# First stage of a fused decoder layer: half-chunk splits, scale columns behind the raw columns, two small products moved

## The chip, the cores and the metric

One NeuronCore of a Trainium2 chip runs the whole layer in one launch. The metric is the device time of one execution in microseconds, lower is better. Five engines work side by side: TensorE (PE; PEld is its weight load), VectorE (DVE), ScalarE (ACT), GpSimd (POOL) and SyncE (SP), which here only issues transfers. They wait for each other by semaphores.

## The reference

The layer has 256 tokens of width 1024. In float32:

- `ada = silu(c) @ w_ada + b_ada` gives six rows of 1024: shift1, scale1, gate1, shift2, scale2, gate2.
- `h = x * (1 + scale1) + shift1`, then `proj = h @ w_in`, whose columns are split among an attention branch (q, k, v), a gated recurrence (q, f, i, g) and two branch gates.
- The two branches are projected and mixed: `mixed = sigmoid(ga) * (ya @ w_branch_a) + sigmoid(gb) * (yb @ w_branch_b)`.
- `x = layer_norm(alpha * x + gate1 * (mixed @ w_out))`, then a second sub-layer that scores 128 x 128 experts for each token, takes 16 per head and sums their outputs, with its own scale, shift, gate and layer norm.

## The kernel before, in words

Every large product is computed at three times its plain cost: both operands are split into a high part (`hi`, rounded by ScalarE's copy) and a low part (`lo`, VectorE's subtraction raw - hi), and TensorE adds hi*hi, hi*lo and lo*hi (`three`).

The work has stages: a first stage over six column blocks of w_in (f, q and i of the recurrence; `FIRST = 6`, `FW = 1536` columns), then blocks 6 to 33 (attention, gates, branch projections, `WOUT` = 26 to 29, the queries `WQ`), then 128 pieces of the expert table u and 128 of v.

**The first stage** goes over the model dimension in `KC = 8` chunks of 128. Chunk c needs three loads from SP, in three rotating slots (`CHUNK_SLOTS = 3`): `ada1` (shift columns and scale columns of w_ada, 512 KB each, one transfer of 1 MB for chunks 1 to 6 and two of 512 KB for chunks 0 and 7), `xT` (128 KB) and `raw1` (768 KB). SP issues them in that order per chunk (`load_ada1`, `load_x`, `load_raw1`). Before it may refill a slot of `ada1`, the modulation three chunks earlier must be done (`mod1_ready`); before it refills `raw1`, the low part three chunks earlier must be done (`lo1_ready`).

For each chunk VectorE runs, in this order: `h_lo(c)` (the low part of the activations, written to `a_lo`, line 1250), then `modulation(c+1)` (two multiply-and-sum passes over 1024 columns against `sc_row`, line 1243: the shift columns, then the scale columns), then `split_lo1(c+1)` (the low part of the weights, 1536 columns, line 1226). Chunk 0 alone has its low part in two halves of 768 (`split_lo1_half`, line 1233). ScalarE runs `a_hi(c)` and `xT(c)` (line 601, both need the modulation of chunk c), then the high part of chunk c+1 (`split_hi1`, line 563). TensorE waits for the low part of the weights and for `a_lo` of its chunk, then runs four blocks (`first_block`) and two row tiles (`first_rows`), and reports `chunk_used`.

**The start**: SP first loads `c_col`; ScalarE issues `lb_raw` and `b_cols` on its own queue, loads a table and computes the sigmoid of c; VectorE forms `sc_col` (line 1253). TensorE runs small products to stay busy (`keep(6)`), spreads `sc_col` over a row (line 942), ScalarE copies it to `sc_row`, and VectorE starts the modulation of chunk 0.

**The products for gate1**: `acc` holds the terms of gate1 by partition. Two products with a matrix of ones (`ones_pp`, line 1046) sum them into px[0] and px[1]. They stand in `after(b)` for b = `WOUT - 1`, between the last branch block and the first block of w_out. `gt1_done` is awaited by GpSimd (which then clears `keys`, line 516, and issues two more clears of `gates_spill`) and, one block later, by VectorE (lines 1407 and 1408). In the first block of w_out (`rows_piece`, `late=True`, second piece) TensorE waits after six of its matmuls for `m_lo_ready` 4, the low part of the last quarter of the mixed activations (VectorE, line 1398).

## Time and profile before

| | |
|---|---|
| median of the runs shown | 1017.04 us (1016.25 to 1017.32, 3 runs) |
| the profiled execution, its own time | 1016.39 us |
| its span | 1014.6 us |
| TensorE busy | 998.4 us (98%) |
| weight loads busy | 920.8 us (91%) |
| VectorE busy | 773.9 us (76%) |
| ScalarE busy | 506.5 us (50%) |
| GpSimd busy | 323.3 us (32%) |

The profile and all rows come from the one profiled execution; its time is 1.8 us more than its span, which is what lies outside the first and last instruction. Busy shares are means over the whole span: the first stage, where this change acts most, is about 50 us of it and has another balance. In a row of the timeline the first number is the start and the second the duration in us; a row with a bracket had idle time before it, and the bracket says how much and what ended it.

### The profile page before, as it was taken

The page shows a single profiled execution, that of the slowest core. Times are in us where ns is not written, and L with a number is a line of the kernel's source. Part 1 is how long each engine was busy: PE and PEld are TensorE (multiplying, and loading weights), DVE is VectorE, ACT ScalarE, POOL GpSimd, SP SyncE. Part 2 cuts the span into 40 slices and gives each one's busy share as a digit, 9 for nine tenths or more (in the row PEclk, how much of TensorE's full clock was granted, in tenths as well). Part 3 has the DMA queues.
Part 4 walks back from the last instruction along what each step waited for, and adds up shares of the span by engine and source line. Part 5 has one row for each costly group of instructions (what it writes and reads, how often), then busy time and mean ns, then how long its engine had stood idle before and what let it go on. Part 6 is the DMA issues. An engine that isn't in the chain of part 4 may idle for free.

```text
span 1014.6 us, 17813 instructions
## 1 busy us (share of the span) xinstructions
PE 998.4 (98%) x6803; PEld 920.8 (91%) x6803; DVE 773.9 (76%) x1580; ACT 506.5 (50%) x730; POOL 323.3 (32%) x206
## 2 busy tenths in 40 slices
PE   8999999999999999999999999999999999999996
PEld 8899889999999999999999999988888888888885
DVE  6979887883998798886678788766665867777666
ACT  4676556455444544445443443454554554454443
POOL 1001000112776678786778867000010000000002
PEclk9999999999999999999999999999999999999999
DMA  9989858776555687777666766677678788887761
GB/s 358 369 286 378 291 195 302 258 222 219 181 176 182 163 192 187 185 187 177 161 153 146 160 147 146 185 217 221 217 238 310 228 253 259 266 265 228 222 206 48
DMA packets 96852, 222.78 MB, mean 220 GB/s; under 512 B 27520, under 2 KB 45952, under 8 KB 96000
## 3 DMA queue, kind: packets, MB, share of 16 engines
q1 hardware_dynamic: 74336, 207.93, 63.4%
q0 software_dynamic: 22144, 13.71, 8.9%
q8 instruction: 54, 0.88, 0.3%
q14 instruction: 30, 0.25, 0.1%
q10 hardware_dynamic: 288, 0.01, 0.0%
HBM read 211.06 MB, written 10.55 MB: 218 GB/s over the span
## 4 chain that ended last, share of the span: by engine, by line
PE 88%; DVE 5%; DMA 2%; ACT 2%; issue 1%; POOL 1%; POOLq 0%; ACTq 0%; DVEq 0%
PE px L1148 33%; PE pw L842 16%; PE pw L843 16%; PE pw L844 16%; PE px L1124 3%; DMA raw<-in_w 2%; DVE w_lo L1204 1%; PE px L1093 1%; DVE lo L1226 1%; DVE ada L1243 0%; ACT hi L563 0%; PE px L1027 0%; ACT w_hi L563 0%; PE px L1010 0%; ACT h2f L734 0%
## 5 line engine op out<-in xcount | busy, mean ns | idle before, releaser
L563 ACT ACTIVATE w_hi<-raw 128x1024 fp32r<-128x1024 f32 x312 | 328.7, 1057 | 314.6 <-PE px L1148 151.7
L1204 DVE TENSOR_TENSOR w_lo<-raw,w_hi 128x1024 fp32r<-128x1024 f32 x285 | 347.3, 1225 | 134.1 <-ACT w_hi L563 131.7
L842 PE MATMUL pw<-a_hi,w_hi 128*128 128x256 f32 x1280 | 366.8, 287 | 0.3 <-DVE a_lo L1454 0.3
L844 PE MATMUL pw<-a_hi,w_lo 128*128 128x256 f32 x1280 | 362.1, 283 | 0.0
L843 PE MATMUL pw<-a_lo,w_hi 128*128 128x256 f32 x1280 | 362.1, 283 | 0.0
L536 POOL DMA_INDIRECT gates_spill<-gate,place x128 | 228.7, 1787 | 82.5 <-issue 47.2
L842 PEld LDWEIGHTS pw<-a_hi,w_hi 128*128 128x128 f32 x1280 | 245.4, 192 | 2.0 <-issue 1.2
L843 PEld LDWEIGHTS pw<-a_lo,w_hi 128*128 128x128 f32 x1280 | 245.5, 192 | 0.2
L844 PEld LDWEIGHTS pw<-a_hi,w_lo 128*128 128x128 f32 x1280 | 245.4, 192 | 0.0
L1148 PE MATMUL px<-w_hi,ws_hi 128*128 128x512 f32 x512 | 159.6, 390 | 0.2 <-DVE ws_lo L1653 0.2
L1148 PE MATMUL px<-w_lo,ws_hi 128*128 128x512 f32 x512 | 159.0, 389 | 0.0
L1148 PE MATMUL px<-w_hi,ws_lo 128*128 128x512 f32 x512 | 158.9, 389 | 0.0
L1148 PEld LDWEIGHTS px<-w_hi,ws_hi 128*128 128x128 f32 x512 | 95.8, 188 | 21.3 <-DVE w_lo L1204 1.0
L1148 PEld LDWEIGHTS px<-w_hi,ws_lo 128*128 128x128 f32 x512 | 96.1, 188 | 20.0
L1148 PEld LDWEIGHTS px<-w_lo,ws_hi 128*128 128x128 f32 x512 | 96.1, 188 | 20.0
L808 ACT ACTIVATE W<-pw 128x512 f32<-128x512 f32 (+11 forms) x64 | 35.5, 555 | 118.6 <-PE pw L844 118.6
L553 POOL TENSOR_TENSOR z<-z,ln_g 128x512 f32<-128x512 f32 x2 | 2.5, 1272 | 247.9 <-ACT z L830 247.9
L469 POOL TENSOR_TENSOR w_lo<-raw,w_hi 128x1024 fp32r<-128x1024 f32 x26 | 62.4, 2405 | 33.2 <-ACT w_hi L563 32.8
L563 ACT ACTIVATE ws_hi<-W 128x256 fp32r<-128x256 f32 x128 | 51.0, 401 | 4.8 <-DVE W L1646 4.7
L1653 DVE TENSOR_TENSOR ws_lo<-W,ws_hi 128x256 fp32r<-128x256 f32 x128 | 53.3, 419 | 0.0
L1646 DVE TENSOR_TENSOR W<-W,g_row 128x128 f32<-128x128 f32 x128 | 36.3, 286 | 18.2 <-DMA g_row<-gates_spill 18.1
L502 POOL DMA_DIRECT2D gates_spill<-zero x16 | 11.8, 748 | 109.6 <-DVE w_lo L1204 109.6
(349 smaller groups left out, 1119.6 us busy)
## 6 DMA issues: line engine op xcount, KB each, us to landing
raw<-in_u SPq DMA_DIRECT2D x128, 512.0 KB, 4.4
raw<-in_v SPq DMA_DIRECT2D x128, 512.0 KB, 4.8
raw<-in_ws SPq DMA_DIRECT2D x56, 512.0 KB, 6.5
ada<-in_ada SPq DMA_DIRECT2D x20, 512.0 KB, 7.7
ada<-in_w_ada SPq DMA_DIRECT2D x16, 512.0 KB, 7.2
gates_spill<-zero POOLq DMA_DIRECT2D x16, 512.0 KB, 7.3
g_row<-gates_spill SPq DMA_DIRECT2D x128, 64.0 KB, 4.6
ada<-in_ada SPq DMA_DIRECT2D x6, 1024.0 KB, 10.4
```

The costliest lines, as they stand in the source:

```text
L469: nc.gpsimd.tensor_tensor(w_lo[:, m % RING], raw[:, m % RING], w_hi[:, m % RING].bitcast(F32), ALU.subtract) \
L536: nc.gpsimd.indirect_dma_start(gates_d, bass.IndirectOffsetOnAxis(ap=place[:, h, k:k + 1], axis=0), gate[0][:, h, k:k + 1], None, compute_ ...
L563: return nc.scalar.activation(out, in_, ACT.Copy, **kw)
L808: last = nc.scalar.activation(W[:, 2 * g:2 * g + 2, 0:left], src[:, :, 0:left], ACT.Gelu)
L842: nc.tensor.matmul(out, lh, rh, start=start and x == 0, stop=False)
L843: nc.tensor.matmul(out, lh, rl, start=False, stop=False)
L844: last = nc.tensor.matmul(out, ll, rh, start=False, stop=stop and x == len(pairs) - 1)
L1124: last = nc.tensor.matmul(px[n % 4][:, y * P:(y + 1) * P], oh_i[n % 2][:, y], oh_j[n % 2][:, y], start=True, stop=True)
L1148: last = nc.tensor.matmul(px[2 * t + half][:, :], l[:, v % RING, q], r[:, half * 512:(half + 1) * 512], start=v == 0 and x == 0, stop=v == ...
L1204: v.tensor_tensor(w_lo[:, m % RING], raw[:, m % RING], w_hi[:, m % RING].bitcast(F32), ALU.subtract).then_inc(lo_ready, 1)
L1646: v.tensor_tensor(W[:, r, 0:P], W[:, r, 0:P], g_row[:, r % RING], ALU.mult).then_inc(w_gated, 1)
L1653: v.tensor_tensor(ws_lo[:, r % RING], W[:, r], ws_hi[:, r % RING].bitcast(F32), ALU.subtract).then_inc(wsplit_lo, 1)
```

## The change

It has four parts. First, the weights of every chunk are split in halves of 768 columns, high part and low part both; VectorE's order becomes `split_lo1(c, 0)`, `h_lo(c)`, `split_lo1(c, 1)`, `modulation(c+1)`, and TensorE starts a chunk when the first half and `a_lo` are there and waits for the second half before its fourth block. Second, the shift columns and the scale columns of every chunk are separate transfers, and SP issues the scale columns behind the chunk's raw columns (for chunk 0 they stay where they were). Third, the two products for gate1 run inside the first block of w_out, ahead of its wait for `m_lo_ready` 4. Fourth, `c_col` is loaded by ScalarE's queue, ahead of `lb_raw`, and no longer by SP's.

```diff
@@ -279,11 +279,10 @@
         piece_used = sem("piece_used")
         act_took, dve_took = sem("act_took"), sem("dve_took")
         c_landed, small_landed, norm_landed = sem("c_landed"), sem("small_landed"), sem("norm_landed")
-        ada1_head_landed = sem("ada1_head_landed")
         x_chunk_landed = [sem(f"x_chunk_landed{c}") for c in range(KC)]
         raw1_head_landed = sem("raw1_head_landed")
         ada1_landed = [sem(f"ada1_landed{s}") for s in range(CHUNK_SLOTS)]
-        ada1_end_landed = sem("ada1_end_landed")
+        scale_landed = [sem(f"scale_landed{s}") for s in range(CHUNK_SLOTS)]
         raw1_landed = [sem(f"raw1_landed{s}") for s in range(CHUNK_SLOTS)]
         hi1_ready, lo1_ready, mod1_ready, h_hi_ready, h_lo_ready, chunk_used, first_done = (sem(s) for s in (
             "hi1_ready", "lo1_ready", "mod1_ready", "h_hi_ready", "h_lo_ready", "chunk_used", "first_done"))
@@ -366,16 +365,18 @@
                 s = c % CHUNK_SLOTS
                 if c >= CHUNK_SLOTS:
                     sp.wait_ge(mod1_ready, c - CHUNK_SLOTS + 1)
-                if 0 < c < KC - 1:
-                    sp.dma_start(ada1[s][:, :, :], ada1_d[c]).then_inc(ada1_landed[s], 16)
-                else:
-                    sp.dma_start(ada1[s][:, 0], ada1_d[c][:, 0]).then_inc(ada1_landed[s], 16)
-                    sp.dma_start(ada1[s][:, 1], ada1_d[c][:, 1]).then_inc(ada1_end_landed if c else ada1_head_landed, 16)
+                sp.dma_start(ada1[s][:, 0], ada1_d[c][:, 0]).then_inc(ada1_landed[s], 16)
+                if c == 0:
+                    load_scale(0)
+
+            def load_scale(c):
+                s = c % CHUNK_SLOTS
+                sp.dma_start(ada1[s][:, 1], ada1_d[c][:, 1]).then_inc(scale_landed[s], 16)
 
             def load_raw1(c):
                 s = c % CHUNK_SLOTS
                 if c >= CHUNK_SLOTS:
-                    sp.wait_ge(lo1_ready, c - CHUNK_SLOTS + 2)
+                    sp.wait_ge(lo1_ready, 2 * (c - CHUNK_SLOTS) + 2)
                 sp.dma_start(raw1[s][:, :], w1_d[c]).then_inc(raw1_landed[s], 16)
 
             def load_x(c):
@@ -388,7 +389,6 @@
                 src = w_ada_d[t * P:(t + 1) * P, 0:ADA_W] if t < KC else ada3_d[c][:, s]
                 sp.dma_start(ada[:, t % ADA_SLOTS], src).then_inc(ada_landed[t % ADA_SLOTS], 16)
 
-            sp.dma_start(c_col[:, :], c_d).then_inc(c_landed, 16)
             load_ada1(0)
             sp.dma_start(raw1[0][:, 0:FW // 2], w1_d[0][:, 0:FW // 2]).then_inc(raw1_landed[0], 16)
             load_x(0)
@@ -397,6 +397,7 @@
                 load_ada1(c)
                 load_x(c)
                 load_raw1(c)
+                load_scale(c)
             load_block(FIRST)
             load_block(FIRST + 1)
             for t in ada_at(FIRST) + ada_at(FIRST + 1):
@@ -575,6 +576,7 @@
                 act.wait_ge(piece_used, used(WQ + r))
                 copy(qpT[:, 2 * r:2 * r + 2], pw[r % 2][:, :].rearrange("p (c t) -> p c t", c=2)).then_inc(act_took, 1)
 
+            act.dma_start(c_col[:, :], c_d).then_inc(c_landed, 16)
             act.dma_start(lb_raw[:, :], lb_d).then_inc(lb_landed, 16)
             act.dma_start(b_cols[:, :], b_cols_d).then_inc(small_landed, 16)
             act.wait_ge(c_landed, 16)
@@ -587,7 +589,9 @@
                 act.wait_ge(raw1_landed[c % CHUNK_SLOTS], 16 * (c // CHUNK_SLOTS + 1))
                 if c >= 2:
                     act.wait_ge(chunk_used, c - 1)
-                copy(hi1[c % 2][:, :], raw1[c % CHUNK_SLOTS][:, :]).then_inc(hi1_ready, 1)
+                for h in range(2):
+                    q = slice(h * FW // 2, (h + 1) * FW // 2)
+                    copy(hi1[c % 2][:, q], raw1[c % CHUNK_SLOTS][:, q]).then_inc(hi1_ready, 1)
 
             for half in range(2):
                 act.wait_ge(sc_row_done, half + 1)
@@ -867,6 +871,15 @@
                                   for k in range(chunks)])
                 last.then_inc(piece_used, 1)
 
+            def gt1_products():
+
+                pe.wait_ge(ada_done, ADA_TILES)
+                pe.wait_ge(pT_ready, HEADS)
+                for half in range(2):
+                    last = nc.tensor.matmul(px[half][:, :], ones_pp[:, :], acc[:, half * 512:(half + 1) * 512],
+                                            start=True, stop=True)
+                last.then_inc(gt1_done, 1)
+
             def rows_piece(b, h, x_hi, x_lo, late=False):
 
                 hi, lo = (w.rearrange("p (k c) -> p k c", k=KC // 2) for w in weights(2 * (b - FIRST) + h))
@@ -874,6 +887,7 @@
                     q = slice(t * P, (t + 1) * P)
                     for ks in (range(2), range(2, 4)):
                         if late and t == 0 and ks[0]:
+                            gt1_products()
                             pe.wait_ge(m_lo_ready, 4)
                         last = three(pw[b % 2][:, t * T:(t + 1) * T],
                                      [(x_hi[:, 4 * h + k, q], x_lo[:, 4 * h + k, q], hi[:, k], lo[:, k]) for k in ks],
@@ -945,11 +959,11 @@
                     last.then_inc(sc_row_done, 1)
             keep(20, px[3])
             for c in range(KC):
-                pe.wait_ge(lo1_ready, c + 2 if c else 1)
+                pe.wait_ge(lo1_ready, 2 * c + 1)
                 pe.wait_ge(h_lo_ready, c + 1)
                 for b in range(HI):
-                    if c == 0 and b == HI - 1:
-                        pe.wait_ge(lo1_ready, 2)
+                    if b == HI - 1:
+                        pe.wait_ge(lo1_ready, 2 * c + 2)
                     first_block(b, c)
                 for t in range(TT):
                     last = first_rows(t, c)
@@ -1039,13 +1053,6 @@
                             last = nc.tensor.transpose(dst[:, c * P:(c + 1) * P], o_nat[:, t, c * P:(c + 1) * P], ident[:, :])
                         last.then_inc(ybT_done, 1)
 
-                if b == WOUT - 1:
-                    pe.wait_ge(ada_done, ADA_TILES)
-                    pe.wait_ge(pT_ready, HEADS)
-                    for half in range(2):
-                        last = nc.tensor.matmul(px[half][:, :], ones_pp[:, :], acc[:, half * 512:(half + 1) * 512],
-                                                start=True, stop=True)
-                    last.then_inc(gt1_done, 1)
             for b in range(FIRST, NA):
                 for h in range(2):
                     m = 2 * (b - FIRST) + h
@@ -1218,27 +1225,22 @@
                     ins = v.scalar_tensor_tensor(acc[:, :], w, sc_col[:, t:t + 1], acc[:, :], ALU.mult, ALU.add)
                 ins.then_inc(ada_done, 1)
 
-            def split_lo1(c):
-
-                dve.wait_ge(hi1_ready, c + 2)
+            def split_lo1(c, h):
+
+                q = slice(h * FW // 2, (h + 1) * FW // 2)
+                dve.wait_ge(hi1_ready, 2 * c + h + 1)
                 if c >= 2:
                     dve.wait_ge(chunk_used, c - 1)
-                v.tensor_tensor(lo1[c % 2][:, :], raw1[c % CHUNK_SLOTS][:, :], hi1[c % 2][:, :].bitcast(F32), ALU.subtract) \
+                v.tensor_tensor(lo1[c % 2][:, q], raw1[c % CHUNK_SLOTS][:, q], hi1[c % 2][:, q].bitcast(F32), ALU.subtract) \
                     .then_inc(lo1_ready, 1)
-
-            def split_lo1_half(h):
-
-                q = slice(h * FW // 2, (h + 1) * FW // 2)
-                dve.wait_ge(hi1_ready, h + 1)
-                v.tensor_tensor(lo1[0][:, q], raw1[0][:, q], hi1[0][:, q].bitcast(F32), ALU.subtract).then_inc(lo1_ready, 1)
 
             def modulation(c):
 
                 w = ada1[c % CHUNK_SLOTS]
                 dve.wait_ge(ada1_landed[c % CHUNK_SLOTS], 16 * (c // CHUNK_SLOTS + 1))
                 for s in range(2):
-                    if s and c in (0, KC - 1):
-                        dve.wait_ge(ada1_end_landed if c else ada1_head_landed, 16)
+                    if s:
+                        dve.wait_ge(scale_landed[c % CHUNK_SLOTS], 16 * (c // CHUNK_SLOTS + 1))
                     x = 2 * c + s
                     ins = v.tensor_tensor_reduce(w[:, s], w[:, s], sc_row[:, :], 1.0, b_cols[:, x:x + 1], ALU.mult, ALU.add,
                                                  mod1[:, x:x + 1])
@@ -1266,14 +1268,13 @@
             dve.wait_ge(b_cols_ready, 1)
             dve.wait_ge(sc_row_ready, 2)
             modulation(0)
-            split_lo1_half(0)
+            split_lo1(0, 0)
             for c in range(KC):
                 h_lo(c)
-                if c == 0:
-                    split_lo1_half(1)
+                split_lo1(c, 1)
                 if c + 1 < KC:
                     modulation(c + 1)
-                    split_lo1(c + 1)
+                    split_lo1(c + 1, 0)
 
             for b in range(FIRST, NA):
 
```

## Rows read from the trace of the kernel before

**Rows 1.** Waits of TensorE over the whole span: total us, times, longest
```profile
PE pw L842 <- DVE a_lo L1250: 3.4, 6, 1.2
PE pw L842 <- DVE m_lo L1398: 0.9, 1, 0.9
```

**Rows 2.** Windows: length, busy PE, PEld, DVE, ACT, POOL, clock, DMA share, GB/s
```profile
35.00:40.00 5.00, 4.76 (x34) 4.18 (x33) 4.77 (x8) 2.70 (x4) 0.00 (x0) 1.00 1.02 406
```

**Rows 3.** Timeline of the last chunk and of one raw landing (start, duration)
```profile
24.67 1.49 ACT L563 ACTIVATE hi<-raw 128x1536 fp32r<-128x1536 f32 x1 [2.36 <-DMA raw<-in_w]
...
43.52 1.28 DVE L1243 CUSTOM_DVE_ANT_0 ada<-ada,sc_row,b_cols 128x1024 f32<-128x1024 f32 x1
43.67 1.49 ACT L563 ACTIVATE hi<-raw 128x1536 fp32r<-128x1536 f32 x1 [2.41 <-DMA raw<-in_w]
...
46.87 0.42 DVE L1250 TENSOR_TENSOR a_lo<-xT,a_hi 128x256 fp32r<-128x256 f32 x1
47.43 0.36 PE L842 MATMUL pw<-a_hi,hi 128*128 128x256 f32 x1 [0.38 <-DVE a_lo L1250]
```

**Rows 4.** Timeline of VectorE, chunk 0, which is already in halves
```profile
10.09 1.28 DVE L1243 CUSTOM_DVE_ANT_0 ada<-ada,sc_row,b_cols 128x1024 f32<-128x1024 f32 x1
11.30 0.95 DVE L1233 TENSOR_TENSOR lo<-raw,hi 128x768 fp32r<-128x768 f32 x1
12.60 0.42 DVE L1250 TENSOR_TENSOR a_lo<-xT,a_hi 128x256 fp32r<-128x256 f32 x1 [0.35 <-ACT xT L601]
13.34 0.96 DVE L1233 TENSOR_TENSOR lo<-raw,hi 128x768 fp32r<-128x768 f32 x1 [0.31 <-ACT hi L563]
14.21 1.28 DVE L1243 CUSTOM_DVE_ANT_0 ada<-ada,sc_row,b_cols 128x1024 f32<-128x1024 f32 x1
```

**Rows 5.** Timeline of VectorE, from chunk 1 to chunk 2
```profile
15.42 1.28 DVE L1243 CUSTOM_DVE_ANT_0 ada<-ada,sc_row,b_cols 128x1024 f32<-128x1024 f32 x1
...
18.29 0.42 DVE L1250 TENSOR_TENSOR a_lo<-xT,a_hi 128x256 fp32r<-128x256 f32 x1
18.63 1.28 DVE L1243 CUSTOM_DVE_ANT_0 ada<-ada,sc_row,b_cols 128x1024 f32<-128x1024 f32 x1
...
19.83 1.28 DVE L1243 CUSTOM_DVE_ANT_0 ada<-ada,sc_row,b_cols 128x1024 f32<-128x1024 f32 x1
```

**Rows 6.** Timeline of SyncE's queue at the start
```profile
0.80 0.39 SPq L391 DMA_DIRECT2D c_col<-in_c  x1
1.25 0.41 SPq L372 DMA_DIRECT2D ada<-in_ada  x1
```

**Rows 7.** Timeline of the start: the product c*sigmoid(c) and who takes it
```profile
3.25 0.17 DVE L1253 TENSOR_TENSOR sc_col<-c_col,c_sig 128x8 f32<-128x8 f32 x1 [3.25 <-ACT c_sig L581]
...
4.73 1.91 PE L942 MATMUL pw<-ident,sc_col 128*128 128x128 f32 x8
```

**Rows 8.** Transfers from 60 to 100 us, all in packets under 8 KB
```profile
DMA packets 3761, 13.67 MB, mean 342 GB/s; under 512 B 431, under 2 KB 431, under 8 KB 3758
```

**Rows 9.** Timeline of TensorE, gate1's products and the first block of w_out
```profile
194.95 1.88 PE L1046 MATMUL px<-acc,ones_pp 128*128 128x512 f32 x4
...
196.79 0.28 PE L843 MATMUL pw<-w_lo,m_hi 128*128 128x256 f32 x1
...
200.14 0.28 PE L844 MATMUL pw<-w_hi,m_lo 128*128 128x256 f32 x1
201.28 0.39 PE L842 MATMUL pw<-w_hi,m_hi 128*128 128x256 f32 x1 [0.86 <-DVE m_lo L1398]
```

**Rows 10.** Timeline of the other engines around the same wait
```profile
196.90 1.81 POOL L516 MEMSET keys<- 128x2048 f32 x1 [24.00 <-PE px L1046]
...
199.01 0.69 DVE L1394 TENSOR_TENSOR mix<-br_a,br_b 128x512 f32<-128x512 f32 x1
...
200.53 0.69 DVE L1398 TENSOR_TENSOR m_lo<-mix,m_hi 128x512 fp32r<-128x512 f32 x1 [0.83 <-ACT m_hi L563]
...
202.40 0.68 DVE L1407 TENSOR_TENSOR gt<-px,gt 128x512 f32<-128x512 f32 x1
```

## The prediction, made before the changed kernel was run

> **What bounds the kernel now.** I read the page first: TensorE is busy for 98% of the span and carries most of the chain that ended last, so a change is worth only what it moves TensorE's work. Next come TensorE's own waits over the whole span [rows 1]. Two of the places that this change touches stand out there: 3.4 us in six waits for `a_lo` (line 1250), all in the first stage, and 0.9 us in one wait for `m_lo` (line 1398), in the first block of w_out. None of the other waits is over 0.7 us but for the 2.0 us before the first matmul. So between the first stage and w_out, and from there on, TensorE runs without a gap that counts, and a shift of TensorE at the end of the first stage should reach the end of the kernel unchanged.
>
> In the first stage the windows show that the transfers are saturated (DMA share 1.02, 406 GB/s) and, what matters for this change, that VectorE is nearly so: 4.77 us busy of 5.00 [rows 2]. The timeline of the last chunk shows what ends last now [rows 3]: its raw columns land at 43.67 us, ScalarE waited 2.41 us for them, then come the high part, the low part and `a_lo`, and TensorE starts the chunk at 47.43, which is 3.76 us after the landing. TensorE's end of the stage hangs on this start.
>
> **First stage in half chunks.** The trace has the new order of VectorE once already, in chunk 0 [rows 4], so its pace can be read. Count from the start of the second (scale) pass of the modulation:
>
> - 10.09 to 11.30: 1.21 us until the first half of the low part starts.
> - 10.09 to 12.60: 2.51 us until `a_lo` starts. The half low part was done by then; `a_lo` waited 0.35 us for ScalarE's two activations, which can't start before the modulation is complete. In the order of before, this time is covered by the full low part of 1536 columns; a half is too short to cover it.
> - `a_lo` to the next instruction: 0.34 us (18.29 to 18.63) [rows 5].
> - second half of the low part to the next modulation: 0.87 us (13.34 to 14.21) [rows 4].
> - shift pass to scale pass: 1.20 us (18.63 to 19.83) [rows 5].
>
> The sum is 2.51 + 0.34 + 0.87 + 1.20 = 4.92 us for one chunk on VectorE. Before, the same round without waits takes 19.83 - 15.42 = 4.41 us [rows 5]. The extra 0.51 us is the gap of about 0.43 us in front of `a_lo` and one more instruction's own cost. Before, VectorE was 0.2 to 0.4 us per chunk faster than the transfers (5.00 less 4.77, or 4.84 less 4.41) and so waited for them; now it needs 4.92 us, a little more than a chunk of 1.97 MB takes at 406 GB/s, which is 4.84 us [rows 2]. **VectorE becomes the bound of the stage.**
>
> The order up to the scale pass of chunk 1 is the same in both kernels, so that pass stays at 15.42 [rows 5]. The scale pass of chunk 7 is six rounds later: 15.42 + 6 x 4.92 = 44.94 us. From it to `a_lo` are 2.51 us [rows 4], from `a_lo` to TensorE 0.56 us (46.87 to 47.43) [rows 3]: TensorE starts the last chunk at 48.01, against 47.43. That is **0.58 us later**. The second half of the low part, ready 0.34 + 0.95 us after `a_lo` starts, is needed only at TensorE's fourth block, 18 matmuls of 0.12 us behind the start, about 2.7 us after `a_lo`; it is covered by 1.4 us.
>
> Splitting ScalarE's high part adds one instruction per chunk. ScalarE was busy for 2.70 us of 5.00 [rows 2] and the raw columns now land earlier, so this is hidden; if it were not, it would cost at most what VectorE's split shows, about 0.1 us per chunk.
>
> **Scale columns behind the raw columns.** No byte is added. The last chunk's raw columns land one 512 KB transfer earlier (0.52 MB at 406 GB/s is 1.3 us), its scale columns where the raw ones landed before, at about 43.67 less the 0.45 us of the next paragraph, 43.2 us. From a scale landing to TensorE are 2.51 + 0.56 = 3.07 us against 3.76 us behind a raw landing, and that is what the reordering could bring. It brings it only where VectorE is waiting for the landing. By the sum above VectorE gets there at 44.94, 1.7 us after it. So I cost the reordering at nothing, with -1.1 us as its best end (43.2 + 3.07 = 46.3 against 47.43). Six more transfers are issued, each some 0.45 us of SP's time; SP waits for slots most of the stage. The refill of `raw1` waits for both halves three chunks back, 0.9 us or so later than now in the last chunks, while some 10 us of transfers stand in the queue: hidden, and if not, it is the third rival.
>
> **c by ScalarE's queue.** SP's first large transfer is issued at 0.80 instead of 1.25 us [rows 6], so that the whole saturated stream can be 0.45 us earlier. With VectorE as the bound this isn't seen. ScalarE has one more issue, about 0.4 us, ahead of its table load; `sc_col`, at 3.25, moves to about 3.7, and TensorE takes it at 4.73 [rows 7], when its filler products end. The cost is nothing; without that cover it would be 0.4 us, at most.
>
> **The products for gate1 in a wait.** They take TensorE from 194.95 to 196.67, one matmul pitch of 0.12 before the matmul at 196.79: 1.72 us [rows 9]. Then thirty matmuls run until 200.14, and TensorE waits until 201.28. After the change the thirty start at 194.95 and end at 198.55, the products fill 198.55 to 200.27, and TensorE waits for `m_lo` again. That write is at 200.53 to 201.22 [rows 10]. Its chain goes back through ScalarE's `m_hi` to VectorE's mix at 199.01, 4 us behind the last branch matmul: VectorE is working off its queue, and nothing in that queue hangs on gate1's products. So TensorE goes on at 201.28 as before: **gain 0**, bounds 0 and -1.72 us. What waits for `gt1_done`: VectorE at 202.40, 2.1 us after the products' new end, and GpSimd's clearing of `keys`, which moves from 196.90 to about 200.4 [rows 10] with two clears of `gates_spill` behind it. The clears then fall among w_out's raw loads, of which none is among TensorE's waits now [rows 1]; I take nothing, and 0.5 us as the bad end, half of the gap that is left at the `m_lo` wait.
>
> **The sum.** 0.58 + 0 + 0 + 0 = +0.6 us on the profiled execution of 1016.39: 1017.0. The median of the runs is 0.65 us above the profiled execution, so the forecast on that scale is 1017.6 us, no change that can be told.
>
> **The rivals.**
>
> *Transfers stay the bound, and the reordering pays.* If VectorE's round is 4.7 us or less, say because ScalarE's activations come earlier, TensorE starts the last chunk at 46.3: -1.1 us, 1015.9. For it: the transfer share is 1.02 now and the margin of the forecast is only 4.92 against 4.84. Against it: the 2.51 us to `a_lo` are a chain of two engines that nothing in the change shortens.
>
> *Gate1's products pay.* If `m_lo` comes as early as TensorE would have it, up to 1.72 us are won there: with the 0.6 us lost in front it gives 1017.6 - 1.7 = 1015.9. Against it: the chain on VectorE [rows 10]. With both of these rivals at once the time is 1017.0 (the median of before) - 1.1 - 1.7 = 1014.2, and that is faster by more than 0.2%.
>
> *The transfers get slower, and the stage with them.* Six transfers of 1 MB become twelve of 512 KB, and their 8 KB packets become 4 KB ones. From 60 to 100 us, where all large transfers are of that kind, the mean was 342 GB/s [rows 8]. If the 1.05 MB of each of the chunks 1 to 6 ran at 342 instead of 406 GB/s, each chunk would take 3.07 - 2.58 = 0.49 us more, 2.9 us in six; the last scale columns would land at 43.2 + 2.9 = 46.1, TensorE start at 49.2, +1.8 us: 1018.8. It decides only from a landing later than 44.94. Against it: in that window the queue wasn't always full, so 342 is a lower bound. The Trainium skill speaks for this rival (DMA: Bandwidth & Descriptors, Bandwidth: batch to at least 1 MiB for 75% of peak, with 341 GB/s measured for 1 MB); by that figure the sum would be this rival's 1018.8. The trace disagrees for the kernel before: with many transfers in flight its stream of 128 KB to 1 MB transfers runs at 406 GB/s [rows 2].
>
> **How the numbers follow.** A change under 0.2%, 2.0 us, is about what a measurement of this kernel can't tell from none. Forecast 0.58 (own range 1017.0 to 1018.3); transfers as the bound 0.20; gate1's products alone 0.08; both 0.04; slower transfers 0.08, a quarter of it beyond 1019.1; something unseen on the slow side 0.02. Faster by over 0.2% takes both gains at once, or one of them with an unseen one: 0.05. Slower by over 0.2%: 0.04. Within: 0.91. The range from 1015.6 to 1018.9 leaves out the double gain and the worse part of the slow side.
>
> **What would show it.** Right: VectorE's scale passes 4.9 us apart without waits for a transfer, an idle gap of 0.4 us before each `a_lo`, the last chunk on TensorE at 48.0; the products for gate1 at about 199 us and a wait for `m_lo` of an us behind them. Wrong: scale passes that start on a landing (first or third rival), or a wait for `m_lo` gone.

## The result: 1018.44 us against 1016.87 us, no change that counts, but 1 us more than forecast

The changed kernel takes 1018.44 us (median of 20 runs, 1016.99 to 1019.28), the kernel before 1016.87 us (20 runs beside them, 1015.89 to 1017.82): ratio 1.0014 [1.0008, 1.0020], 1.57 us slower, which is within 0.2%. The forecast was 1017.6 us, 0.6 us slower than the 1017.04 us of the three runs known then. The measured time is inside the wide range, 1015.6 to 1018.9, and just outside the forecast's own one, 1017.0 to 1018.3. The profiled execution of after takes 1018.42 us, its span is 1016.6 us.

The page's first part and TensorE's waits (total us, times, longest) of the changed kernel, which answer to [rows 1]:

```profile
PE 998.8 (98%) x6803; PEld 920.6 (91%) x6803; DVE 775.2 (76%) x1587; ACT 506.9 (50%) x737; POOL 325.5 (32%) x206
...
PE pw L846 <- DVE a_lo L1252: 4.0, 8, 0.8
PE pw L846 <- DVE m_lo L1399: 0.8, 1, 0.8
...
PE pw L956 <- DVE sc_col L1255: 0.4, 1, 0.4
```

`a_lo` now holds TensorE up eight times instead of six, 4.0 us instead of 3.4. The wait for `m_lo` is there as before. The last line is new: TensorE waits 0.4 us for `sc_col`, before the first stage has begun.

The last round of the first stage on VectorE, and TensorE's last chunk (start, duration), which answer to [rows 3, 4]:

```profile
40.73 1.28 DVE L1245 CUSTOM_DVE_ANT_0 ada<-ada,sc_row,b_cols 128x1024 f32<-128x1024 f32 x1
...
43.24 0.42 DVE L1252 TENSOR_TENSOR a_lo<-xT,a_hi 128x256 fp32r<-128x256 f32 x1 [0.35 <-ACT xT L605]
...
45.66 1.28 DVE L1245 CUSTOM_DVE_ANT_0 ada<-ada,sc_row,b_cols 128x1024 f32<-128x1024 f32 x1
...
48.17 0.42 DVE L1252 TENSOR_TENSOR a_lo<-xT,a_hi 128x256 fp32r<-128x256 f32 x1 [0.35 <-ACT xT L605]
48.74 0.36 PE L846 MATMUL pw<-a_hi,hi 128*128 128x256 f32 x1 [0.44 <-DVE a_lo L1252]
```

One round is 45.66 - 40.73 = 4.93 us, with the gap of 0.35 us in front of `a_lo` and with no wait for a transfer. All six rounds are alike: (45.66 - 16.09) / 6 = 4.93. TensorE starts the last chunk at 48.74 instead of 47.43, 1.31 us later.

How the shift of TensorE grows along the span, in the two profiled executions:

| mark | before | after | difference |
| --- | --- | --- | --- |
| first scale pass of VectorE | 10.09 | 10.76 | +0.67 |
| scale pass of chunk 1 | 15.42 | 16.09 | +0.67 |
| TensorE's last chunk | 47.43 | 48.74 | +1.31 |
| the matmul behind the `m_lo` wait | 201.28 | 202.59 | +1.31 |
| the first one-hot product (`oh_j`) behind the w_q and u products | 603.55 | 604.87 | +1.32 |
| the last matmul | 1006.17 | 1008.18 | +2.01 |

The table splits the 2.0 us into three: 0.67 before the change's halves have any effect, 0.64 from the halves (0.58 was forecast), and 0.69 in the last 400 us, where the two kernels have the same code. The last is within the scatter of single executions: from the same mark to the last matmul, before takes 402.62 us, after 403.31 and in its second profile 402.93, the other experiments 402.18 to 403.38. The timed medians differ by 1.57 us.

The start of the changed kernel, which answers to [rows 6, 7]:

```profile
0.80 0.41 ACTq L579 DMA_DIRECT2D c_col<-in_c  x1
0.80 0.39 SPq L368 DMA_DIRECT2D ada<-in_ada  x1
...
4.92 0.21 ACT L583 ACTIVATE c_sig<-c_col 128x8 f32<-128x8 f32 x1 [1.44 <-DMA c_col<-in_c]
5.16 0.17 DVE L1255 TENSOR_TENSOR sc_col<-c_col,c_sig 128x8 f32<-128x8 f32 x1 [5.16 <-ACT c_sig L583]
5.38 2.08 PE L956 MATMUL pw<-ident,sc_col 128*128 128x128 f32 x8 [0.45 <-DVE sc_col L1255]
...
10.76 1.28 DVE L1245 CUSTOM_DVE_ANT_0 ada<-ada,sc_row,b_cols 128x1024 f32<-128x1024 f32 x1
```

c is issued at 0.80 us, the same as before, but the sigmoid that waits for it starts at 4.92: 4.1 us after the issue. Before, `sc_col` was there at 3.25. So TensorE, which took `sc_col` at 4.73 [rows 7], now starts at 5.38, and VectorE's stage starts later by about as much. That is the first thing to test.

### The profile page after: what moved, and what is told of

Read it like the earlier page. It is cut to its first block, busy times and chain, and to the rows that moved or that the text cites. A ratio compares the mean times of both kernels' runs of the same rounds, so it can differ in the third digit from the quotient of the medians.

```text
span 1016.6 us, 17839 instructions
## 1 busy us (share of the span) xinstructions
PE 998.8 (98%) x6803; PEld 920.6 (91%) x6803; DVE 775.2 (76%) x1587; ACT 506.9 (50%) x737; POOL 325.5 (32%) x206
## 4 chain that ended last, share of the span: by engine, by line
PE 84%; DVE 8%; DMA 3%; ACT 3%; issue 2%; POOL 0%; POOLq 0%; SPq 0%; ACTq 0%; DVEq 0%
PE px L1155 29%; PE pw L846 16%; PE pw L847 16%; PE pw L848 16%; PE px L1131 3%; DMA g_row<-gates_spill 2%; DVE w_lo L1211 2%; DVE ada L1245 2%; PE px L1100 1%; ACT a_hi L605 0%; ACT w_hi L564 0%; DVE lo L1234 0%; DMA c_col<-in_c 0%; ACT xT L605 0%; PE px L1041 0%
## 5 line engine op out<-in xcount | busy, mean ns | idle before, releaser
L537 POOL DMA_INDIRECT gates_spill<-gate,place x128 | 231.0, 1804 | 82.1 <-issue 43.7
```

The costliest lines, as they stand in the source:

```text
L537: nc.gpsimd.indirect_dma_start(gates_d, bass.IndirectOffsetOnAxis(ap=place[:, h, k:k + 1], axis=0), gate[0][:, h, k:k + 1], None, compute_ ...
```

## Experiments

All kernels compute everything the reference asks for. Besides each ratio I give the start of TensorE's last chunk in the profiled execution (before: 47.43, after: 48.74), since what lies behind it hardly depends on the change. The theory was: VectorE's round of 4.93 us is the bound, and a late c adds to it. The rivals: the queue of ScalarE is slow in itself; the transfers are the bound after all.

### c back on SyncE's queue

```
-            act.dma_start(c_col[:, :], c_d).then_inc(c_landed, 16)
+            sp.dma_start(c_col[:, :], c_d).then_inc(c_landed, 16)   # ahead of load_ada1(0)
```

> The changed kernel with one part undone: c_col is loaded first by SP's queue again. Theory (the late landing of c costs 0.67 us at the start, and since VectorE's rounds of 4.92 us bound the first stage, all of it reaches the end): the first scale pass back at 10.1 us, the last chunk's first matmul at 48.05 instead of 48.73, total 0.7 us under the changed kernel, 0.6 to 0.9 us over the kernel before. Rival (the stage is bound by transfers, so the start doesn't matter): the last chunk starts at 48.7 or, since the stream starts 0.45 us later, at 49.2.

Measured: 1017.64 against 1016.78 us, 1.0008 [0.9999, 1.0017]. From its trace:

```profile
4.73 1.46 PE L956 MATMUL pw<-ident,sc_col 128*128 128x128 f32 x8
6.02 1.06 PE L956 MATMUL px<-ident,sc_col 128*128 128x128 f32 x8
...
14.74 1.28 DVE L1245 CUSTOM_DVE_ANT_0 ada<-ada,sc_row,b_cols 128x1024 f32<-128x1024 f32 x1 [0.27 <-DMA ada<-in_ada]
...
20.10 1.28 DVE L1245 CUSTOM_DVE_ANT_0 ada<-ada,sc_row,b_cols 128x1024 f32<-128x1024 f32 x1 [0.35 <-DMA ada<-in_ada]
...
47.82 0.36 PE L846 MATMUL pw<-a_hi,hi 128*128 128x256 f32 x1 [0.43 <-DVE a_lo L1252]
```

`sc_col` is back at 3.26 and TensorE's wait is gone. The first scale pass starts at 9.06 (10.1 was expected), 1.7 us earlier than in after; 0.65 us of that are c's, by the start of TensorE's products (4.73 against 5.38), the rest is that these products ran faster in this execution. But the scale passes of chunks 1 and 2 then wait for their landings (0.27 and 0.35 us), and of the 1.7 us 0.92 are left at the last chunk. A start earlier than the transfers allow is not paid out.

### The large loads held back instead, c still on ScalarE's queue

```
-            act.dma_start(lb_raw[:, :], lb_d).then_inc(lb_landed, 16)
+            sp.dma_start(lb_raw[:, :], lb_d).then_inc(lb_landed, 16)   # ahead of load_ada1(0)
```

> The changed kernel, but SP issues the small load of lb_raw first (4 KB) in place of ScalarE's queue, so SP's large loads start at 1.25 us as before, while c stays on ScalarE's queue, issued at 0.80. Theory A (c was late because its small packets stand among the large transfers that SP now starts at 0.80): c lands at about 2.5 us and sc_col is written at about 3.6, first scale pass at 10.1. Theory B (ScalarE's queue is slow by itself): c lands at 4.9 as in the changed kernel, sc_col at 5.1, first scale pass at 10.8.

Measured: 1017.71 against 1016.78 us, 1.0007 [0.9998, 1.0017]; last chunk at 48.20.

```profile
0.80 0.39 SPq L392 DMA_DIRECT2D lb_raw<-in_lb  x1
0.80 0.41 ACTq L580 DMA_DIRECT2D c_col<-in_c  x1
1.25 0.41 SPq L368 DMA_DIRECT2D ada<-in_ada  x1
3.02 0.21 ACT L583 ACTIVATE c_sig<-c_col 128x8 f32<-128x8 f32 x1
```

c is issued by ScalarE at 0.80 as in after, and the sigmoid starts at 3.02 with no wait for it. What differs on the queues is that the small `lb_raw` has changed places, and that by this the first large transfer comes 0.45 us later. So ScalarE's queue is not slow: c was late because it stood among large transfers. The Trainium skill (DMA: Bandwidth & Descriptors, Issuing engines are not separate DMA queues) says that transfers started by different engines run on the same sixteen DMA engines and interleave there; the trace agrees, with 4.1 us to c's landing beside a large load that is issued in the same moment, and at most 2.2 us ahead of it.

### Part 2 alone: the scale columns behind the raw columns

```
-                if 0 < c < KC - 1:
-                    sp.dma_start(ada1[s][:, :, :], ada1_d[c]).then_inc(ada1_landed[s], 16)
+                sp.dma_start(ada1[s][:, 0], ada1_d[c][:, 0]).then_inc(ada1_landed[s], 16)
...
                 load_raw1(c)
+                load_scale(c)
```

> The kernel before with part two alone: shift and scale columns as separate transfers, the scale columns behind the raw columns, the low part still whole. Theory (the transfers aren't slowed, and VectorE's round of 4.41 us leaves them the bound): the last scale columns land at 43.7, TensorE starts the last chunk 1.21 + 1.67 + 0.56 = 3.44 us after that, at 47.1 to 47.2, 0.2 to 0.3 us before the 47.43 of before; total within 0.5 us of before. Rival (4 KB packets and 512 KB transfers are slower): landing at 45 to 46.6, start at 48.5 to 50, total 1 to 2.5 us over.

Measured: 1017.86 against 1016.78 us, 1.0010 [1.0001, 1.0019]; last chunk at 48.16 where 47.1 to 47.2 was expected. A miss.

```profile
44.72 1.28 DVE L1245 CUSTOM_DVE_ANT_0 ada<-ada,sc_row,b_cols 128x1024 f32<-128x1024 f32 x1 [1.10 <-DMA ada<-in_ada]
48.16 0.36 PE L844 MATMUL pw<-a_hi,hi 128*128 128x256 f32 x1 [1.11 <-DVE a_lo L1252]
```

Here VectorE is not the bound, and its scale passes follow the landings: 4.83 us apart up to chunk 6, then 5.60 to the last one, which waits 1.10 us for a landing at 44.7. The last landing of the stage was 43.67 before [rows 3]. The bytes are the same, and they take 1 us longer.

### Is it the order or the size?

The loads stay in the old order (modulation columns, x, raw), but those of the modulation are two transfers of 512 KB.

```
-                if 0 < c < KC - 1:
-                    sp.dma_start(ada1[s][:, :, :], ada1_d[c]).then_inc(ada1_landed[s], 16)
-                else:
...
+                sp.dma_start(ada1[s][:, 0], ada1_d[c][:, 0]).then_inc(ada1_landed[s], 16)
+                sp.dma_start(ada1[s][:, 1], ada1_d[c][:, 1]).then_inc(scale_landed[s], 16)
```

> The kernel before with shift and scale columns as two transfers of 512 KB in every chunk, but in the old order, both ahead of x and raw. It tells why the stage's last bytes land 1 us later in every kernel with the new loads (44.3 to 45.0 against 43.7 to 43.9). Theory size (4 KB packets, more transfers): the last raw columns land at 44.6 to 44.9 and the last chunk starts at 48.4. Theory order (the last transfer of the stage now shares the queue with the pieces behind it, or other effects of the place): 43.7 to 43.9 and 47.4.

Measured: 1017.53 against 1016.55 us, 1.0009 [1.0000, 1.0018].

```profile
44.47 1.49 ACT L559 ACTIVATE hi<-raw 128x1536 fp32r<-128x1536 f32 x1 [2.52 <-DMA raw<-in_w]
...
48.23 0.36 PE L838 MATMUL pw<-a_hi,hi 128*128 128x256 f32 x1 [0.50 <-DVE a_lo L1246]
```

The new order isn't needed for the late landing: with it undone, the last landing is still at 44.47 instead of 43.67 and the last chunk at 48.23. What is left of part 2 in this kernel is the size, six transfers of 1 MB that became twelve of 512 KB with 4 KB packets (which of the two it is, packets or transfers, wasn't separated). A chunk then takes 4.82 us of the stream, against 4.6 to 4.8 before. Over 40 us of the stage (length, busy PE, PEld, DVE, ACT, POOL, clock, DMA share, GB/s), before and then this kernel:

```profile
5.00:45.00 40.00, 36.90 (x256) 33.39 (x256) 34.62 (x52) 20.26 (x25) 0.13 (x2) 1.00 1.02 411
5.00:45.00 40.00, 36.21 (x251) 32.62 (x251) 34.20 (x51) 19.23 (x25) 0.01 (x1) 1.00 1.03 404
```

With the order changed too (part 2 alone) it is 405 GB/s. The stream isn't emptier but slower, by some 1.5%, which is an estimated 0.6 to 0.7 us in 40. The Trainium skill (DMA: Bandwidth & Descriptors, Bandwidth) has the rule to batch transfers to a mebibyte or more; the trace agrees in the direction, with these 1.5% here.

That the order costs nothing isn't shown. In the eight profiles with the scale columns last, the last of them landed 5.1 to 5.8 us behind those of chunk 6 in seven, and 4.8 us behind in one, the second profile of after; in the six with the raw columns last, the last of these landed 4.9 to 5.1 us behind the ones before. So the order may add some tenths at the very end.

### Part 1 alone: the halves

```
-                copy(hi1[c % 2][:, :], raw1[c % CHUNK_SLOTS][:, :]).then_inc(hi1_ready, 1)
+                for h in range(2):
+                    q = slice(h * FW // 2, (h + 1) * FW // 2)
+                    copy(hi1[c % 2][:, q], raw1[c % CHUNK_SLOTS][:, q]).then_inc(hi1_ready, 1)
```

(with the low part and TensorE's waits in halves, as in the change)

> The kernel before with part one alone: every chunk in halves, loads in the order of before, c on SP, gate1's products where they were. Theory (VectorE's order sets the round): scale passes 4.92 us apart, a gap of 0.35 us before each a_lo, the last chunk on TensorE at 48.0 to 48.1, total 0.6 us over before. Rival (what slowed the stage was the new transfer order, not the halves): rounds of 4.8 us set by landings, the last chunk at 47.0 (43.67 + 0.8 + 0.9 + 0.9 + 0.6), total 0.4 us under before.

Measured: 1017.02 against 1016.78 us, 1.0002 [0.9993, 1.0011].

```profile
39.80 1.28 DVE L1240 CUSTOM_DVE_ANT_0 ada<-ada,sc_row,b_cols 128x1024 f32<-128x1024 f32 x1
...
42.31 0.42 DVE L1247 TENSOR_TENSOR a_lo<-xT,a_hi 128x256 fp32r<-128x256 f32 x1 [0.35 <-ACT xT L603]
...
44.73 1.28 DVE L1240 CUSTOM_DVE_ANT_0 ada<-ada,sc_row,b_cols 128x1024 f32<-128x1024 f32 x1
```

The rounds are 4.93 us and there is the gap of 0.35 us before `a_lo`, without part 2 and with c on time. The last chunk starts at 47.81, and would at 48.06 if the first scale pass were at before's 10.09 instead of 9.84; 48.01 was forecast.

### Part 4 alone: c by ScalarE's queue

```
-            sp.dma_start(c_col[:, :], c_d).then_inc(c_landed, 16)
+            act.dma_start(c_col[:, :], c_d).then_inc(c_landed, 16)   # ahead of lb_raw
```

> The kernel before with part four alone: c_col by ScalarE's queue. Theory (c lands late, but here the transfers bound the stage, which start 0.45 us earlier): first scale pass at 10.8 instead of 10.1, yet the last raw columns land at about 43.2 and the last chunk starts at about 47.0; total 0.3 to 0.5 us under before. Rival (the late start is paid here too): the last chunk at 48.1, total 0.7 us over before.

Measured: 1016.86 against 1016.59 us, 1.0002 [0.9993, 1.0011]; last chunk at 47.63 where 47.0 was expected. A miss.

```profile
5.19 0.21 ACT L581 ACTIVATE c_sig<-c_col 128x8 f32<-128x8 f32 x1 [1.70 <-DMA c_col<-in_c]
...
43.87 1.49 ACT L562 ACTIVATE hi<-raw 128x1536 fp32r<-128x1536 f32 x1 [2.64 <-DMA raw<-in_w]
47.63 0.36 PE L842 MATMUL pw<-a_hi,hi 128*128 128x256 f32 x1 [0.61 <-DVE a_lo L1250]
```

Two readings. c is late here too, with the old sizes and order: 5.19 less 0.80 is 4.4 us, and TensorE waits for `sc_col` until 5.65 instead of 4.73. And the last raw columns, though the large stream is issued 0.45 us earlier, land no earlier: 43.87 against 43.67, where 43.2 was expected. What the edit was to bring isn't there even where the landings are the bound (the five profiles with these loads as before lie between 43.67 and 43.99). The late c costs nothing that can be measured here: in this execution TensorE's products ran fast, so that the first scale pass came at 10.11 after all, and VectorE waits for landings in this kernel, which set the last chunk anyway.

### Part 3 alone: the products for gate1

```
+                            gt1_products()
                             pe.wait_ge(m_lo_ready, 4)
```

> The kernel before with part three alone: gate1's products ahead of the wait for the last quarter of m_lo. Theory (VectorE's queue sets m_lo): the matmul behind the wait starts at 201.3 as before, the products take 1.7 us of what was TensorE's work before and the rest of the gap, 0.9 us, stays; total the same within 0.2 us. Rival (TensorE's order sets m_lo): it starts at 199.6, total 1.7 us under before.

Measured: 1016.96 against 1016.59 us, 1.0004 [0.9995, 1.0013].

```profile
198.68 1.88 PE L875 MATMUL px<-acc,ones_pp 128*128 128x512 f32 x4
...
201.40 0.39 PE L842 MATMUL pw<-w_hi,m_hi 128*128 128x256 f32 x1 [0.85 <-DVE m_lo L1401]
```

The products now stand in the wait, and the wait behind them still ends when it ended: from the start of the last chunk to the matmul behind it are 201.40 - 47.56 = 153.84 us, as before (201.28 - 47.43 = 153.85) and as in after (202.59 - 48.74 = 153.85). The gain is 0.

### A cut at 1024 columns instead of 768

If the gap in front of `a_lo` is what makes the halves cost, a longer first part covers it. Added to the first experiment's kernel:

```
+def part(c, h):
+    cut = 256 * HI if c else FW // 2
+    return slice(cut, FW) if h else slice(0, cut)
```

> The kernel of e1_c_on_sp with another cut: chunks 1 to 7 are split at 1024 columns, not 768, so that the first part (1.14 us) fills VectorE's gap before a_lo and the second (512 columns) takes 0.6 us. TensorE waits for the second part ahead of its two row tiles. Theory (the gap is what makes VectorE the bound): VectorE's round is 2.51 + 0.34 + 0.60 + 1.20 = 4.65 us, under the transfers' 4.8, so the last scale columns' landing at 43.7 decides; the last chunk starts at 46.75 to 46.9, total 0.5 to 0.7 us under before. Rival (VectorE bound for another reason, or transfers slower): the last chunk at 48 or later, total as e1.

Measured: 1017.34 against 1016.59 us, 1.0007 [0.9998, 1.0016]; last chunk at 47.46 where 46.75 to 46.9 was expected.

```profile
41.73 0.42 DVE L1260 TENSOR_TENSOR a_lo<-xT,a_hi 128x256 fp32r<-128x256 f32 x1
...
44.38 1.28 DVE L1253 CUSTOM_DVE_ANT_0 ada<-ada,sc_row,b_cols 128x1024 f32<-128x1024 f32 x1 [0.42 <-DMA ada<-in_ada]
47.46 0.36 PE L852 MATMUL pw<-a_hi,hi 128*128 128x256 f32 x1 [0.68 <-DVE a_lo L1260]
```

The gap is gone, and VectorE waits for landings again (scale passes 4.82 us apart, the last one 0.42 us late). What was expected and isn't there is the landing: 44.3 instead of 43.7. With a faster VectorE the small transfers are the bound.

### m_lo earlier

VectorE writes the first low part of w_out's second block ahead of the mix of the last branch piece; `m_lo` comes behind both. In this kernel, built on the last one, it is written behind the mix.

```
-                    split_lo(2 * (b - FIRST))
+                    if e != BRANCH + 3:
+                        split_lo(2 * (b - FIRST))
...
-                    if r < 3:
-                        split_lo(2 * (b - FIRST) + 1)
+                    split_lo(2 * (b - FIRST) + (r < 3))
```

> The kernel of e7_cut_1024, and in the block that makes the last quarter of m_lo VectorE runs the first low part of that block (1.14 us) behind the mix, in its wait for ScalarE's m_hi, instead of ahead of br_b. Theory (VectorE's queue sets the wait in w_out): m_lo about 0.8 us earlier, TensorE's gap behind gate1's products shrinks from 0.9 to about 0.1 us, total 0.8 us under e7, 1.3 to 1.5 us under before. Rival (something else sets it): the gap stays at 0.9 us and the total is that of e7.

Measured: 1016.46 against 1016.59 us, 1.0000 [0.9991, 1.0009]; 0.88 us less than the last kernel, as expected, but only 0.13 us under before, where 1.3 to 1.5 us were expected.

```profile
198.45 0.69 DVE L1404 TENSOR_TENSOR mix<-br_a,br_b 128x512 f32<-128x512 f32 x1
199.18 1.23 DVE L1219 TENSOR_TENSOR w_lo<-raw,w_hi 128x1024 fp32r<-128x1024 f32 x1
200.32 0.68 DVE L1407 TENSOR_TENSOR m_lo<-mix,m_hi 128x512 fp32r<-128x512 f32 x1
201.06 0.39 PE L852 MATMUL pw<-w_hi,m_hi 128*128 128x256 f32 x1
```

TensorE's gap is gone. The low part covers the time in which ScalarE makes `m_hi`, and the path from the last chunk to w_q is 181.47 us instead of 182.28: 0.81 us, the whole gap. The gain that part 3 aimed at lay on VectorE's queue, not on TensorE's. The total missed its mark because the last chunk starts at 48.00 in this profile, behind a landing at 44.9.

### What is good in all of it, on the kernel before

The halves with the cut at 1024 and `m_lo` earlier; loads, c and gate1's products as before.

> The kernel before (transfers, their order, c and gate1's products as before) with every chunk from 1 on cut at 1024 columns and with the first low part of w_out's second block moved behind the mix. Theory: VectorE's round of 4.65 us stays under the transfers, the last raw columns land at 43.7; from there ScalarE needs 1.6 us for both high parts and 1.1 us for its activations, a_lo at 46.3, TensorE at 46.9 instead of 47.43; and the wait in w_out is 0.8 us shorter, as in e8: total 1.2 to 1.4 us under before. Rival (the cut costs as much as it brings, as in e7): the last chunk at 47.4 and total 0.7 to 0.8 us under.

Measured: 1015.63 (1014.80 to 1016.57) against 1016.55 us, 0.9989 [0.9980, 0.9998]. It beats both kernels, by 0.9 us and 2.5 us; 1.2 to 1.4 us under before were expected, and the last chunk at 46.9.

```profile
43.99 1.58 ACT L569 ACTIVATE hi<-raw 128x1024 fp32r<-128x1024 f32 x2 [2.38 <-DMA raw<-in_w]
47.16 0.36 PE L850 MATMUL pw<-a_hi,hi 128*128 128x256 f32 x1 [0.45 <-DVE a_lo L1255]
...
200.20 0.39 PE L850 MATMUL pw<-w_hi,m_hi 128*128 128x256 f32 x1
```

The landing is at 43.99, TensorE's last chunk 3.17 us behind it instead of 3.76 [rows 3], and w_out's gap is gone: 201.28 - 200.20 = 1.08 us earlier.

### After and the first experiment once more

The first experiment had moved c and 0.8 us, with intervals wider than that. Both were timed again, unchanged.

> The changed kernel once more, for a second profile and beside e11 on one chip. Theory (c lands late every time, at 4.9 to 5.2 us, because of the large transfers around it, and what follows moves by a few tenths with the moment at which TensorE's products get fast): sc_col at 5.2 to 5.4, first scale pass 10.1 to 10.8, rounds of 4.93 us, total 0.4 to 0.8 us over e11. Rival (the late first scale pass of the first profile was only scatter of the start): no difference to e11 within 0.3 us.

> The kernel of e1_c_on_sp once more (the changed kernel with c_col first on SP's queue). Theory: sc_col at 3.3, first scale pass anywhere in 9.0 to 10.2, rounds of 4.93 us, last chunk 34.7 us plus 3.08 behind the first scale pass; total 0.4 to 0.8 us under e10. Rival: as e10 within 0.3 us.

Measured: after 1018.10 against 1016.55 us, 1.0014 [1.0005, 1.0023]; with c on SyncE 1017.75, 1.0012 [1.0002, 1.0021]. In the profiles the last chunk is at 49.25 and 48.00. The profiles repeat the first pair: in after, `sc_col` is late again and TensorE waits 0.57 us for it. The first scale pass of after came at 11.27, later than the 10.1 to 10.8 expected. The medians show less of it than the profiles do: they differ by 0.35 us, just under the 0.4 to 0.8 expected, and can't be told from the rival's 0.3.

What the kernels say together (us; last chunk as the difference of the profiles, the total as the difference of the medians; where `m_lo` is early, the total has 0.81 us less in it):

| kernel | first scale pass | last chunk | total |
| --- | --- | --- | --- |
| after, twice | 10.76, 11.27 | +1.31, +1.82 | +1.57, +1.55 |
| c back on SyncE, twice | 9.06, 10.04 | +0.39, +0.57 | +0.86, +1.20 |
| c on ScalarE, large loads later | 10.22 | +0.77 | +0.93 |
| halves alone | 9.84 | +0.38 | +0.24 |
| order alone | 9.79 | +0.73 | +1.08 |
| split in place | 10.01 | +0.80 | +0.98 |
| c alone | 10.11 | +0.20 | +0.27 |
| gate1 alone | 9.49 | +0.13 | +0.37 |
| cut at 1024 | 9.18 | +0.03 | +0.75 |
| and m_lo earlier | 9.56 | +0.57 | -0.13 |
| the combined one | 10.17 | -0.27 | -0.92 |

## Why the prediction held on the halves and on gate1's products, and failed on c and on a landing

**VectorE becomes the bound of the stage: right, in size too.** 4.92 us a round were forecast, 4.93 measured, in after and with the halves alone. From after's own scale pass of chunk 1, 16.09, the forecast's 6 x 4.92 + 2.51 + 0.56 gives 48.68; TensorE started at 48.74.

**Gate1's products, gain 0: right.** Forecast relative to the last chunk: products at 198.55, a wait of an us behind them, the wait's end where it was. In after, 1.31 us later as a whole:

```profile
199.87 1.88 PE L879 MATMUL px<-acc,ones_pp 128*128 128x512 f32 x4
201.81 1.81 POOL L517 MEMSET keys<- 128x2048 f32 x1 [27.60 <-PE px L879]
201.84 0.69 DVE L1399 TENSOR_TENSOR m_lo<-mix,m_hi 128x512 fp32r<-128x512 f32 x1 [0.82 <-ACT m_hi L564]
202.59 0.39 PE L846 MATMUL pw<-w_hi,m_hi 128*128 128x256 f32 x1 [0.85 <-DVE m_lo L1399]
203.72 0.68 DVE L1408 TENSOR_TENSOR gt<-px,gt 128x512 f32<-128x512 f32 x1
```

The products start at 199.87 (198.56 without the shift); `m_lo` comes on VectorE's time [rows 10]. GpSimd's clear of `keys` moved behind them without a shift of TensorE (+1.31 in front of it, +1.32 at 604.87), and VectorE's `gt` at 203.72 is 1.32 us later, like everything else. Both rivals in which the products pay fall.

**The scale columns behind the raw columns, cost 0: right in after, but with a wrong landing time.** The last scale columns were to land at 43.2, 1.7 us before VectorE gets to them. In the two profiles of after they were issued at 35.09 and 35.59 and landed 9.7 and 8.2 us later, at 44.8 and 43.8:

```profile
DMA to landing us min/median/max: 9.7/9.7/9.7
DMA to landing us min/median/max: 8.2/8.2/8.2
```

VectorE got to them at 45.66 and 46.17, so the margin was 0.9 us in the first. Two terms failed: the size of a transfer does matter in a full stream (third rival, thought to need a landing later than 44.94), and the 0.45 us of the next step didn't reach the last landing. The third rival's mechanism is real, at 0.8 us with the size alone and 1.0 us with the order too, instead of the 2.9 us worked out from [rows 8]. In after it is hidden behind VectorE's round; without the halves (part 2 alone), or with a faster VectorE (cut at 1024), it is the bound. The first rival, "the reordering pays", falls twice: VectorE's round was 4.93 us, and the landing at 43.2 that it counts on wasn't there either.

**c by ScalarE's queue, cost 0 and at most 0.4 us: wrong.** `sc_col` was to move from 3.25 to 3.7 and stay under TensorE's filler products until 4.73. I counted the issue and not what the transfer meets: it was the same 0.45 us that lets the large loads go first, or in the same moment, that holds c up. `sc_col` came at 5.16 and 5.29. Where VectorE has no slack, such a delay of its start stays to the last chunk (16.09 to 48.74 in after, without one wait for a transfer), and it was the halves that had taken the slack. That the two parts cost more together than alone follows from these rows; the two of them without the rest were not run.

The size can be read where TensorE takes `sc_col`: at 4.72 or 4.73 in the eleven profiles with c on time, at 5.38 and 5.51 in after's two, at 5.65 in that of c alone.

```profile
5.65 1.16 PE L942 MATMUL pw<-ident,sc_col 128*128 128x128 f32 x8 [0.71 <-DVE sc_col L1253]
```

That is 0.65, 0.78 and 0.92 us for c. From there to the first scale pass are 5.38 us in after and 5.36 before, so in this pair 0.65 of the 0.67 us are c's. Elsewhere this stretch scatters (5.76 in after's second profile, 4.46 in c alone, 4.33 in the first profile with c on SyncE). So the first scale pass is at 10.7 in the mean of the three profiles with a late c and at 9.8 in the eleven others, 0.9 us; in the medians, after is at +1.57 and +1.55, the three runs with all else of the change and c on time at +0.86, +0.93 and +1.20, so 0.6 us. The intervals, some 0.9 us to either side each, don't tell these apart, and a cost of nearly nothing or of 1 us isn't excluded by the times. The profiles show the late `sc_col` in all three.

**The sum.** 0.58 + 0.6 for c are 1.2 us of the 1.57. The rest, 0.4 us, isn't settled (the profiles don't have it: 0.67 + 0.64 are their 1.31 at the last chunk): the nine runs of kernels with 512 KB scale transfers lie 0.3 us in the mean above what their last chunk says, the four others 0.1, and single ones by -0.3 to +0.7; one profiled execution per run can't hold the two groups apart. I leave it open.

## What to carry to other kernels

By these runs, a transfer of a few KB that heads a chain of dependences must be issued ahead of the first large transfer of any queue; another queue doesn't protect it. When an engine's own round becomes the bound of a stage, each delay of its start reaches the end, so a cost that was covered before has to be priced again; and a wait on TensorE is filled in vain while its end is set by another engine's queue: look there for what stands ahead of the write that ends it.

## What wasn't expected of the hardware

**The time to a small transfer's landing.** c took at most 2.2 us from its issue where the first large load came 0.45 us behind it, and 4.1, 4.2 and 4.4 us where both were issued at 0.80.

**A stream that starts earlier moves more, but its last landing needn't come earlier.** With the large loads issued at 0.80 instead of 1.25, c alone had moved 16.01 MB by 42 us where before had moved 15.91, about 0.25 us of the stream; yet its last raw landing was at 43.87 against 43.67. A single landing scatters: 43.67 to 43.99 with the loads as before, and 44.8 and 43.8 for the last scale columns in the two profiles of after.

**The start scatters by over 1 us, with the same code.** TensorE's two groups of eight small products for `sc_col` took 1.16 and 1.06 us in the profile of c alone, 1.46 and 1.06 with c on SyncE, and 2.08 and 1.52 in after; the second group there:

```profile
7.25 1.52 PE L956 MATMUL px<-ident,sc_col 128*128 128x128 f32 x8
```

Where it has no gap, TensorE starts with 6 to 8 small products per us and goes on with 11 or 12. Two windows of one us (length, busy TensorE and its products, granted clock, DMA share, GB/s), in both of which it had no gap; first c alone:

```profile
7.00:8.00 1.00, 1.00 (x12) 1.00 1.12 425
```

and after, its second execution:

```profile
7.00:8.00 1.00, 1.00 (x6) 1.00 1.06 410
```

The pace nearly doubles at a moment that differs between executions: before 7 us in these of c alone and c on SyncE, at 8 or 9 in before and after, behind 10 in after's second one, while the granted clock reads 1.00, the 2.4 GHz level, throughout. `sc_row`, and with it VectorE's first pass, hangs on these products, so the first scale pass lay anywhere from 9.06 to 11.27, and of the 0.9 us between the means above some 0.1 to 0.2 are this, since c's own part is 0.65 to 0.92. What sets the moment wasn't found.
